# Hybrid decoder layer on eight cores: one tile's gate matmuls moved, value loads issued by another queue, first weight columns split by other engines

### Which function is being tuned?

```
h  = RMSNorm(x)
u  = h @ W_in            # columns: q, k, v, output gate, decay code, LRU branch xr, LRU gate xg
# LRU, four tiles of 128 channels:
xc = causal_conv4(xr)
r, i = sigmoid(xc @ w_a + b_a), sigmoid(xc @ w_x + b_x)      # block-diagonal, "gates"
a  = exp(-8 * r * softplus(-lambda));  scan of  h_t = a_t h_(t-1) + sqrt(1-a_t^2) i_t xc_t
# GLA: chunked linear attention, decays from log_sigmoid(code @ w_gk + b_gk) / 16
x  = x + concat(GLA, LRU) @ W_out
x  = x + CrossAttn(RMSNorm(x), RMSNorm(mem))                  # keys from mem: "xk"
x  = x + ConvFFN(RMSNorm(x));  final RMSNorm
```

### Which lines change?

The second half of the gates of tile 3 goes from ahead of the first block of ("k", 1) to ahead of the third (the blocks run in the order 4, 5, 6, 7, 0, 1, 2, 3). The four value loads are issued by SyncE ahead of the first token slot, instead of by ScalarE between its exp and its square root; both wait for s_upper, which TensorE raises after the fourth block of ("k", 1). The first 256 columns of slots 0 and 1 are rounded by ScalarE and their rest is taken by VectorE, both between the two halves of the first row block of x, instead of by GpSimd.

```diff
@@ SyncE
             for n in range(3, N_SLOTS):
+                if n == SLOT["xt", 0]:
+                    sp.wait_ge(s_upper, 1)
+                    for v in (SLOT["v", h] for h in range(GLA_HEADS)):
+                        sp.dma_start(raw(v)[:, :], wstream[W_ROW[v], :, :]).then_inc(s_raw[RAW_OF[v][0]], 16)
                 if ORDER[n][0] != "v":
                     slot(n)
@@ GpSimd
-            for n in range(2):
-                pool.wait_ge(s_first[n], 16)
-                split(n, slice(0, FIRST_COLS), s_fsh, s_fs, n + 1)
@@ TensorE
-            big(("k", 1), {4: (lambda: gates(3, 1),), 7: (mem_squares,)}, (4, 5, 6, 7, 0, 1, 2, 3))
+            big(("k", 1), {6: (lambda: gates(3, 1),), 7: (mem_squares,)}, (4, 5, 6, 7, 0, 1, 2, 3))
@@ ScalarE
                         act.activation(a_hi[:, 0, hs], x[:, 0, hs], ACT.Identity, scale=col("g_mix")).then_inc(s_hhi, 1)
+                        if b == 0:
+                            for n in range(2):
+                                act.wait_ge(s_first[n], 16)
+                                act.activation(w_hi[:, n, 0:FIRST_COLS], raw(n)[:, 0:FIRST_COLS],
+                                               ACT.Identity).then_inc(s_fsh, 1)
...
             step(act.activation(gk_a[:, :, :], gk_a[:, :, :], ACT.Exp, scale=-1.0))
-            act.wait_ge(s_upper, 1)
-            for n in (SLOT["v", h] for h in range(GLA_HEADS)):
-                act.dma_start(raw(n)[:, :], wstream[W_ROW[n], :, :]).then_inc(s_raw[RAW_OF[n][0]], 16)
             step.settle()
             lru_roots(3)
@@ VectorE
+                    if k == 0 and b == 0:
+                        cs = slice(0, FIRST_COLS)
+                        for n in range(2):
+                            dve.wait_ge(s_fsh, n + 1)
+                            dve.tensor_tensor(w_lo[:, n, cs], raw(n)[:, cs], w_hi[:, n, cs].bitcast(F32),
+                                              ALU.subtract).then_inc(s_fs, 1)
...
-                    dve.wait_ge(s_fs, 2)
```

### Where does the old version spend its time?

The page is one execution under the profiler, slowest core; times in us unless marked ns, Lnnn a source line. Parts: engine busy times, 40 slices in busy tenths (PEclk is TensorE's granted clock), DMA queues, the critical chain, the costliest instruction groups (busy, mean ns, idle before and its releaser), DMA issues.

```text
span 375.0 us, 6260 instructions; the slowest of 8 cores (370.4 to 375.0 us)
## 1 busy us (share of the span) xinstructions
PE 364.7 (97%) x2424; PEld 314.5 (84%) x2424; DVE 247.9 (66%) x422; ACT 210.6 (56%) x343; POOL 90.2 (24%) x73
## 2 busy tenths in 40 slices
PE   8999999999889999999999999999999999999993
PEld 8767867776658999999899798899898888889982
DVE  2799796999983999614153112334579888887584
ACT  3894749798988639503113120424458676666554
POOL 3079000003000000680008595791420000000000
PEclk9999999999989999999999999999999999999999
DMA  7992732416069014941199999908999999999401
GB/s 204 331 315 78 253 113 63 162 56 170 0 169 296 40 58 128 288 149 58 38 291 325 343 342 336 291 14 244 293 322 322 317 331 333 336 330 310 163 0 56
DMA packets 22476, 77.50 MB, mean 207 GB/s; under 512 B 2672, under 2 KB 3504, under 8 KB 22320
## 3 DMA queue, kind: packets, MB, share of 16 engines
q1 hardware_dynamic: 21296, 73.70, 61.5%
q10 hardware_dynamic: 1152, 3.41, 2.8%
HBM read 76.58 MB, written 0.52 MB: 206 GB/s over the span
## 4 chain that ended last, share of the span: by engine, by line
PE 71%; DVE 13%; DMA 6%; POOL 4%; ACT 2%; issue 2%; SPq 1%; DVEq 0%; POOLq 0%
PE ps L596 22%; PE ps L1062 8%; PE ps L606 6%; PE ps L1099 6%; PE ps L812 6%; PE ps L586 5%; PE ps L961 4%; DMA raw_h<-wstream 3%; PE ps L684 3%; POOL w_lo L521 3%; DVE w_lo L1434 2%; DMA x<-xT 2%; DVE lru_xc L1534 2%; PE ps L645 1%; DVE lru_ix L1557 1%
## 5 line engine op out<-in xcount | busy, mean ns | idle before, releaser
L516 POOL TENSOR_SCALAR w_hi<-raw_own 128x1024 fp32r<-128x1024 f32 x12 | 13.5, 1127 | 110.3 <-DVE lru_ix L1557 49.6
L1434 DVE TENSOR_TENSOR w_lo<-raw_own,w_hi 128x1024 fp32r<-128x1024 f32 x27 | 33.3, 1249 | 0.7 <-ACT w_hi L1141 0.7
L1141 ACT ACTIVATE w_hi<-raw_own 128x1024 fp32r<-128x1024 f32 x23 | 23.9, 1053 | 4.4 <-DMA raw_own<-wstream 2.3
L596 PEld LDWEIGHTS ps<-ht,raw_early 128*128 128x128 f32 x208 | 24.6, 190 | 0.6
L596 PE MATMUL ps<-ht,raw_early 128*128 128x130 f32 x208 | 24.9, 274 | 0.0
L606 PE MATMUL ps<-a_hi,w_hi 128*128 128x512 f32 x64 | 21.6, 419 | 0.0
L596 PEld LDWEIGHTS ps<-h_own,raw_own 128*128 128x128 f32 x160 | 18.5, 190 | 2.1 <-issue 2.0
L606 PE MATMUL ps<-a_lo,w_hi 128*128 128x512 f32 x64 | 20.1, 397 | 0.0
L606 PE MATMUL ps<-a_hi,w_lo 128*128 128x512 f32 x64 | 19.8, 390 | 0.0
L1062 PE MATMUL ps<-w_hi,ht_hi 128*128 128x512 f32 (+1 forms) x48 | 19.5, 407 | 0.0
L1339 ACT ACTIVATE ht<-x,par 128x130 f32<-128x130 f32 x16 | 6.5, 404 | 23.1 <-DVE x L1755 23.1
(11 more groups left out here) (294 smaller groups left out, 1037.4 us busy)
## 6 DMA issues: line engine op xcount, KB each, us to landing
raw_own<-wstream SPq DMA_DIRECT2D x52, 512.0 KB, 7.2
raw_early<-wstream SPq DMA_DIRECT2D x28, 512.0 KB, 8.3
raw_h<-wstream SPq DMA_DIRECT2D x26, 512.0 KB, 9.1
raw_gla<-wstream SPq DMA_DIRECT2D x14, 512.0 KB, 9.7
x<-xT SPq DMA_DIRECT2D x7, 512.0 KB, 10.4
raw_own<-xtok SPq DMA_DIRECT2D x7, 512.0 KB, 4.7
raw_h<-wstream ACTq DMA_DIRECT2D x4, 512.0 KB, 7.7
mem_raw<-memT SPq DMA_DIRECT2D x1, 1024.0 KB, 4.8
```

The costliest lines, as they stand in the source:

```text
L516: pool.tensor_scalar(w_hi[:, i % SPLIT, :], raw(n)[:, :], 1.0, 1.0, ALU.mult, ALU.mult).then_inc(s_hi["pool"], 1)
L596: mm = pe.matmul(out, w[:, k * P:(k + 1) * P], rhs(k), start=(i == 0), stop=(i == KT - 1))
L1141: act.activation(w_hi[:, i % SPLIT, :], raw(n)[:, :], ACT.Identity).then_inc(s_hi["act"], 1)
L1434: dve.tensor_tensor(w_lo[:, i % SPLIT, :], raw(n)[:, :], w_hi[:, i % SPLIT, :].bitcast(F32), ALU.subtract).then_inc(s_lo["dve"], 1)
```

### What were the times without the change?

| what | value |
|---|---|
| median of 3 executions | 375.48 us (375.44 to 377.09) |
| the profiled execution's own time | 376.69 us |
| its span (slowest core) | 375.0 us; all cores 370.4 to 375.0 |
| mean granted TensorE clock, by core | 0.994 to 0.999 of full |
| TensorE matmuls busy | 364.7 us, 97% of the span |
| VectorE / ScalarE / GpSimd busy | 247.9 / 210.6 / 90.2 us |
| TensorE's only idle stretch from 92 to 138 us | 2.33 us before 104.47, ended by VectorE's w_lo (L1434) |
| granted clock from 100 to 110 us / from 110 to 160 us | 0.83 / 1.00 |
| issue of the four value loads on ScalarE's queue | from 113.83, 2.59 us in all |
| first value projection on TensorE | from 124.83 |
| TensorE's warm-up matmuls / the first projection's first | from 1.09 / at 7.71 |
| GpSimd's split of the first columns of slots 0 and 1 | 5.28 to 8.45 us |

### What was expected?

TensorE was taken to bound the stretch, doing the same work in another order; 375.5 us plus a new 1.1 us wait at memory key 4 made 376.6 us. Likeliest 376.7 us, range 375.3 to 378.7.

### Faster or slower?

Slower: a run takes 0.71% more time than it did.

| | before | changed |
|---|---|---|
| median of 22 executions each | 375.25 us (lowest 374.14) | 377.86 us (lowest 377.30) |
| ratio, with 95% interval | | 1.0071 (1.0058 to 1.0084) |
| the profiled execution's own time / its span | 376.69 / 375.0 us | 377.30 / 375.2 us |
| spans of the eight cores | 370.4 to 375.0 us | 372.4 to 375.2 us |
| cores whose TensorE clock fell between 130 and 142 us, over memory keys 2 to 4 (the key stretch) | 0 of 8 | 5 of 8 |

What follows compares the result with a forecast made beforehand.

Steps and rivals of the forecast that it cites:

- Moving the gates frees nothing on TensorE: Stretch up to 104.47: TensorE's wait ends with VectorE's w_lo wherever the gates stand, so moving them frees nothing.
- The sigmoids start 3.5 us later, the root and VectorE 1.9 us: ScalarE's last sigmoids, from 106.52, start 3.5 us later; its square root and VectorE's lru_ts come 3.5 - 1.6 = 1.9 us later.
- the other term: ScalarE before its square-root table load: 1.58 us of value-load issue go, set against the later sigmoids.
- TensorE will wait 1.1 us, before memory key 4: Scaling of key 0 ends near 139.1, not 137.2; TensorE, starting key 4 at 138.0, waits about 1.1 us, never given back.
- The strongest way to slower by more: the new wait lowers the clock, 1.7 us: Behind the new wait at key 4, TensorE's clock falls: another 1.7 us, making 378.3; slower by over 0.5% given 0.25.
- Nothing won or lost at the start: Start up to 12.5 us: the chain runs over the transfer of x, not the split, so no gain or loss.
- the value loads: zero: Value loads leave at the same signal by another queue: zero effect.

### Why the prediction held in its range and missed in its steps

The main cause: by moving the second half of tile 3's gates behind two blocks, VectorE's chain came about 2.3 us later, and TensorE stood for 1.9 us on every core before memory key 2, whose bank was still held by the second tile of GLA keys; behind that wait the clock fell on five of eight cores, which cost another 1.5 us there. With the gates put back alone the kernel took 374.7 to 375.2 us against 377.86 us; with the gates moved alone in the kernel before it took 379.4 us; with only the scaling of that key tile moved ahead in the changed kernel the ratio to before fell from 1.0071 to 1.0033.

- The forecast was 376.7 us in a range of 375.3 to 378.7 us, most likely slower by less than half a per cent. Measured: 377.86 us, slower by 0.71%. The range held. A change within half a per cent, given a chance of 0.63, did not come; slower by more, given 0.25, did. That the range held is in part luck, since the wait came at another place and the clock behind it was not in the sum.
- "Moving the gates frees nothing on TensorE": right. The projection waits for VectorE's w_lo (1.2 us on core 6) before as after.
- "The sigmoids start 3.5 us later, the root and VectorE 1.9 us": nearly right, by two errors that offset each other. On core 6, with the start of the projection taken out, the sigmoids came 2.6 us later, not 3.5. The two blocks that now stand ahead of the gates take 3.0 us there; the forecast had taken them from rows of core 0 with a lowered clock in them. And before the change ScalarE was itself busy until 104.8, 0.35 us behind the end of the gates. Of the other term, only 0.46 us of ScalarE's wait could go, where core 0 had 1.58 us. VectorE came 2.3 us later.
- "TensorE will wait 1.1 us, before memory key 4": this step failed. The reason given was that VectorE's scaling of memory key 0 had 0.8 us to spare. But on the same VectorE chain an earlier result had none: the scaling of the second GLA key tile ended at 129.12 on core 6, and memory key 2, which needs its bank, began at 129.26, the 0.14 us of a hand-over later. On core 0, from which the forecast was read, the two stand at 131.96 and 132.11. I had followed the first wait of the code that I found, not the first that the delay would reach. The wait came there, 1.9 us long, and hid the one before memory key 4. With the scaling of that tile moved ahead, the first wait was gone and the forecast one appeared, 1.4 to 1.5 us long; the ratio to before was 1.0033.
- "The strongest way to slower by more: the new wait lowers the clock, 1.7 us": this came true on five of eight cores, behind the wait before memory key 2, and cost 1.5 us (10.36 against 8.87 us for 72 matmuls). It was left out of the likeliest case. Behind the wait that was forecast, where it stood alone, the clock fell on no core. Over all undisturbed executions 54 of 160 cores had a mean granted clock of 0.993 or less, with the gates moved alone 15 of 24, with the key scaling moved ahead 4 of 64, with the gates back 0 of 24, and in the kernel before 9 of 136. These counts do not say where the clock fell, and they miss some drops: core 6 of the changed kernel has a mean of 0.994 with one. As the slowest of eight cores sets the time, one such core is enough.
- "Nothing won or lost at the start" and "the value loads: zero": right as single changes, with ratios of 1.0011 (0.9989 to 1.0032) and 1.0003 (0.9958 to 1.0048). But the value loads count once ScalarE's chain has become critical: the gates alone cost 1.1%, with loads and split moved as well 0.7%. With the gates moved alone TensorE's wait was 1.9 us plus the 0 to 1.0 us that ScalarE idled behind the issue of the loads, and on two cores waits for GpSimd's split also lowered the clock at the start. How much of the time the loads and the split give back was not tried apart.

The sum by the traces, from the start of the long stretch of 36 matmuls in the first projection to the end of the core's span: 345.6 to 347.5 us before (mean 346.3; core 0 with its accident left out). In the changed kernel it is 348.1 to 348.6 us (mean 348.3) on the three cores whose clock stayed up, and 349.4 to 350.5 us (mean 349.9) on the five whose clock fell. So the wait costs about 2.0 us and the clock about 1.6 us more. With the scaling of the second GLA key tile moved ahead it is 347.5 to 348.8 us (mean 348.1): what that edit gives back is the clock and hardly any of the wait. The time grew by 2.6 us and not by 3.6 us. It is the slowest core's, and before that can be a core with an accident, as in the profile; whether this makes up the difference was not shown. The long stretch also began 0.7 us earlier in this one profile, which the split alone does not confirm.

### What carries over to other kernels?

When an engine off the critical path is delayed, walk down everything that it hands to the critical engine in order of time, with the slack of each, and stop at the smallest one; here two results of one engine, with 0 to 0.4 us and with 0.8 us to spare, lay 5 us apart, and only the second was looked at. Buffers given back (a bank scaled out) count as results as much as data does. Take the terms from more than the slowest core, whose rows may hold an accident, and price a new wait of TensorE of about 2 us at up to nearly twice its length.

### What did the runs show of the hardware?

**Between 100 and 142 us, behind long stretches of matmuls, a wait of 1.9 us lowered TensorE's clock sometimes, one of 1.5 us or less never.** In the changed kernel and the one with the gates moved alone, eleven cores waited 1.9 or 2.0 us before memory key 2 and the clock fell on six; all five that waited 2.1 to 2.8 us fell, as did core 0 of the kernel before behind a wait of 2.33 us. Where VectorE scaled the second key tile ahead of the decay scans, all eight cores waited 1.4 or 1.5 us and none fell, nor did any of the 55 that waited 1.2 to 1.4 us near 103 us. This does not carry to other stretches: with the gates moved alone the clock of two cores fell near 12 us, behind a wait of 1.7 us, three matmuls and a wait of 0.7 us, and with the value loads moved alone that of one core fell to 0.50 near 182 us, behind short matmuls of 64 rows in part and no wait that the profile shows. The Trainium skill, page "TensorE: Matmul & The Clock Gate", section "Part 1: The HAM clock gate", says that the clock has two levels, 1.2 and 2.4 GHz, and that the window of activity it is set by runs free of the kernel. By that, equal waits may end differently, and the traces agree: in the changed kernel 1.9 us lowered it on cores 0, 4, 5, 6 and 7 and not on 1, 2 and 3.

**VectorE and GpSimd slow each other, and at this place it was GpSimd that lost on all cores but one.** At 102 us GpSimd rounds a slot while VectorE takes the rest of another. On core 0 of the kernel before:

```profile
102.30 1.05 POOL L516 TENSOR_SCALAR w_hi<-raw_own 128x1024 fp32r<-128x1024 f32 x1 [10.53 <-PE ps L606]
102.34 2.08 DVE L1434 TENSOR_TENSOR w_lo<-raw_own,w_hi 128x1024 fp32r<-128x1024 f32 x1
```

On core 6 of the kernel before:

```profile
102.08 1.20 DVE L1434 TENSOR_TENSOR w_lo<-raw_own,w_hi 128x1024 fp32r<-128x1024 f32 x1
102.30 1.88 POOL L516 TENSOR_SCALAR w_hi<-raw_own 128x1024 fp32r<-128x1024 f32 x1 [10.78 <-PE ps L606]
```

On 55 of the 56 cores in the seven undisturbed profiles GpSimd lost (1.87 to 2.15 us instead of 1.05), which costs nothing. What decides it stays open: on 53 cores VectorE had begun first, by up to 0.23 us. On core 0 GpSimd had begun 0.04 us earlier, but on two cores of other runs it began 0.01 and 0.03 us earlier and lost all the same. On core 0 VectorE lost, w_lo took 2.08 us instead of 1.20, TensorE waited 2.33 us instead of 1.2 and its clock fell: that made this core the slowest, 375.0 us against 370.4 to 373.1 us of the others, and put the lowered clock into the rows that the forecast was read from. The Trainium skill, page "GPSIMD Engine Reference", section "1. Specifications", says that GpSimd shares its interfaces to on-chip memory with VectorE and that they contend when VectorE's instruction has two inputs from there. This w_lo has two such inputs, and the trace agrees with 1.88 against 1.05 us.
